# A fused streaming encoder layer: weights stored by chunk, a third casting engine, and a new order for all engines

## What was changed

The host lays the weights out as 25 blocks of 128 x 2048, so that each partition of a chunk is one run of 8 KB (before: runs of 2 KB or 4 KB). GpSimd takes a quarter of the casts. The first six chunks are issued by ScalarE and the others by SyncE (before: by SyncE and ScalarE). The projections of h and c come ahead of a, in the order of the weights and of the work. `make_plan` gets new lengths, due times, predecessors and offsets, other times for the first four tiles and the last two, and treats DMA queues as rings that share the transfer engines. ScalarE begins with one activation of one column. The body of each unit stays as it is.

```diff
+CAST_BY = [("DVE", "ACT", "DVE", "POOL")[i % 4] if i < 64 else ("ACT", "DVE", "POOL", "DVE")[i % 4] for i in range(NW)]
...
-KINDS = ("q", "k", "v", "a", "h", "c", "b", "z")
+KINDS = ("q", "k", "v", "h", "c", "a", "b", "z")
...
-PERIOD = 26.0
-
-LENGTH = {"X": 0.6, "P": 1.78, "S": 0.55, "V": 0.35, "st": 0.1, "wo": 1.75, "g": 1.75, "p": 0.45,
-          "sqx": 1.05, "scx": 1.05, "q": 0.5, "k": 0.5, "a": 0.5, "h": 0.5, "z": 0.5, "vf": 0.5, "sqc": 0.55, "sqa": 0.6, "e": 0.77, "sqm": 1.05, "scm": 1.05, "t": 0.5, "sqf": 1.05,
-          "xT": 1.1, "mask": 0.4, "tab": 4.5, "v": 0.6, "sa": 0.63, "u": 0.65, "taps": 3.3, "b": 0.63, "sz": 1.3, "m": 0.77, "y": 1.6, "rd": 0.12, "ys": 0.5, "m1": 0.72, "gm": 0.68, "fin": 1.2,
-          "rx": 1.0, "hist": 0.3, "rr": 1.0, "rm": 1.0, "gx": 1.28, "rf": 1.0, "pT": 0.65, "gf": 3.0, "ck": 0.7, "cv": 0.7,
-          "x": 0.5, "Tx": 1.25, "TP": 1.2, "Ty": 1.2, "Tm": 1.25, "ystore": 0.5, "ko": 0.5, "vo": 0.5, "co": 0.5, "vn": 1.2}
+PERIOD = 25.97
+
+FIRST = {"q": (28.86, 17.06), "k": (34.02, 4.83), "v": (20.89, 12.56), "a": (39.35, -1.22), "h": (38.41, 14.3), "c": (23.88, 13.39), "b": (66.52, -4.15), "z": (34.64, -9.69), "S": (27.35, 24.44), "st": (66.62, 1.21), "wo": (71.67, 7.65), "g": (93.53, 9.14)}
+THEN = {"q": -4.66, "k": -2.37, "h": 4.48, "c": 9.84, "v": 14.66, "a": 15.54, "b": 17.84, "z": 20.86, "S": 15.78, "st": 34.78, "wo": 52.38, "g": 69.22}
+APART = -6.9, 5.74
+AFTER_S = 6.28
+SECOND, RAMP = 93.3, 32.51
+
+CAST_DUE = 22.1, 13.61
+LOADER = "SP"
+
+LAST = {31: (-2.82, 9.91, 31.1), 32: (-16.72, 24.62, -10.72)}
+
+SLACK = {"x": 0, "ystore": 0, "Tx": 4.32, "fin": 1.09, "sqx": 4.02, "scx": 0.09, "TP": 0, "Tm": 0.92}
+
+LATE = {"x": -29.23, "sqx": -14.31, "rx": -23.83, "scx": -21.36, "Tx": -15.2, "q": 8.66, "k": 6.85, "v": 2.34, "a": -0.95, "sa": -4.99, "h": 14.19, "u": -7.48, "b": 5.07, "z": -11.93, "sz": -2.84, "sqc": -0.99, "y": 9.52, "sqa": 2.99, "rd": 3.42, "rr": 2.31, "ys": 20.78, "Ty": -9.94, "sqm": 13.73, "rm": 15.48, "scm": 9.14, "Tm": 10.98, "sqf": -2.15, "rf": 22.03, "fin": 28.36, "ystore": 4.64, "m1": 8.59, "t": -1.18, "gm": 3.23, "gx": -13.49, "m": 3.93, "e": 5.57, "TP": 8.78, "hist": 5.56, "taps": 7.19, "pT": -18.51}
+AHEAD, LAG, EARLY = 24.1, 0.14, 2.44
...
-def arrival(c):
-
-    return (7.5, 12.0, 16.5, 20.5, 25.5, 28.5)[c] if c < 6 else 28.5 + 3.1 * (c - 5)
...
-        t = {"q": 13.0 + 2.6 * n, "k": 21.5 + 1.8 * n, "v": 31.0 + 1.8 * n, "a": 36.5 + 12.0 * n}
-        t.update({k: 46.0 + 4.0 * i + 10.5 * n for i, k in enumerate(("h", "c", "b", "z"))})
-        score, apart, stat, wo, g = 28.5 + 14.4 * n, 3.6, t["z"] + 6.5, 78.0 + 10.0 * n, 95.0 + 14.0 * n
...
+        t = {k: first + more * n for k, (first, more) in FIRST.items()}
+        score, apart, stat, wo, g = t["S"], APART[0], t["st"], t["wo"], t["g"]
...
-        b = 94.0 + 30.0 * min(n - GROUP, 2) + PERIOD * max(n - GROUP - 2, 0)
-        t = {k: b + PERIOD / 8 * i for i, k in enumerate(KINDS)}
-        score, apart, stat, wo, g = b + 11.3, PERIOD / 4, b + 32.0, b + 53.5, b + 70.0
+        b = SECOND + RAMP * min(n - GROUP, 2) + PERIOD * max(n - GROUP - 2, 0)
+        early = LAST.get(n, (0.0, 0.0, 0.0))
+        t = {k: b - early[0] + THEN[k] for k in KINDS}
+        score, apart, stat, wo, g = b + THEN["S"] - early[1], APART[1], b + THEN["st"] - early[0], b + THEN["wo"] - early[2], b + THEN["g"] - early[2]
...
+def cast_before(n):
+
+    return [("W", max(i for i in range(n) if CAST_BY[i] == e), 0) for e in ("DVE", "ACT", "POOL")]
...
-        out = [("Tx", n, 0), ("xT", n, 0), ("P", n - 1, j), ("W", W_IN[j] - 1, 0), ("W", W_IN[j] - 2, 0)]
-        if j in "hcbz":
-            out.append(("P", n, KINDS[KINDS.index(j) - 1]) if j != "h" else ("P", n - 1, "z"))
+        out = [("Tx", n, 0), ("xT", n, 0), ("P", n - 1, j), *cast_before(W_IN[j])]
+
+        out += {"q": [("S", n - XT, 3)], "k": [("S", n - 2, 3)], "v": [("V", n - 2, 3)], "a": [("V", n - 2, 3), ("P", n, "c")], "h": [("P", n - 1, "c")], "c": [("P", n, "h"), ("P", n - 3, "z")], "b": [("P", n, "c"), ("P", n - 1, "z")], "z": [("wo", n - 2, 1)]}.get(j, [])
+
+        if j == "z":
+            out += [("P", n, k) for k in KINDS if k != "z"]
...
-    return [("g", n, j), ("pT", n, 0), ("W", W_P - 1, 0)]
-
-
-def make_plan(ahead=6.0, lag=0.12):
+        return [("Tm", n, 0), ("p", n, 0) if j else ("p", n - 1, 1), ("gx", n - 2, 1), *cast_before(W_G)]
+    return [("g", n, j), ("pT", n, 0), *cast_before(W_P)]
...
-        work["W", i, 0] = ("DVE" if i % 2 else "ACT", (0.45 if i < 64 else 0.75) if i % 2 else (0.65 if i < 64 else 1.1), [("W", i - 2, 0), ("L", c, 0)], arrival(c) + 2.0, arrival(c))
+        work["W", i, 0] = (CAST_BY[i], {"DVE": 0.47, "ACT": 0.7, "POOL": 1.4}[CAST_BY[i]] * (1.0 if i < 64 else 1.7), [("L", c, 0)] + [("W", max((b for b in range(i) if CAST_BY[b] == CAST_BY[i]), default=-1), 0)], CAST_DUE[0] + CAST_DUE[1] * c, 0.0)
...
-    begin = [("x", 0, 0), ("L", 0, 0), ("x", 1, 0), ("L", 1, 0), ("x", 2, 0), ("L", 2, 0), ("x", 3, 0), ("L", 3, 0), ("rel", 0, 0), ("L", 4, 0), ("L", 5, 0)]
+
+    begin = [("x", 0, 0), ("x", 1, 0), ("x", 2, 0), ("x", 3, 0), ("rel", 0, 0)]
...
-    for c in range(6, NCHUNK):
-        work["L", c, 0] = ("ACT", 0.5, [("L", c - 1, 0)] + [("W", i, 0) for i in range(NW) if CHUNK_OF[i] == tenant(c)], arrival(c) - 9.0, 0.0)
-    work["tab", 0, 0] = ("DVE", LENGTH["tab"], [("rel", 0, 0)], 26.0, 23.0)
+    for c in range(NCHUNK):
+        work["L", c, 0] = (LOADER if c >= 6 else "ACT", 0.45, [("W", i, 0) for i in range(NW) if CHUNK_OF[i] == tenant(c)], c - 40.0, 0.0)
...
+    def transfers(until):
+
+        nonlocal clock
+        busy = [r for r in rings.values() if r]
+        t = min([coming[0][0]] if coming else [], default=1e9)
+        if busy:
+            t = min(t, clock + len(busy) * min(left[r[0]] for r in busy))
+        if t > until or t == 1e9:
+            return False
+        for r in busy:
+            left[r[0]] -= (t - clock) / len(busy)
+        clock = max(clock, t)
+        for r in busy:
+            if left[r[0]] < 1e-6:
+                u = r.pop(0)
+                landed(u, t + AFTER + (1.4 if u[0] == "pT" else 0.0))
+        while coming and coming[0][0] <= t:
+            _, u = coming.pop(0)
+            left[u] = TRANSFER[u[0]] * (min(u[1] + 1, 5) / 5 if u[0] == "TP" else 1.0)
+            rings[work[u][0]].append(u)
+        return True
...
+        if u[0] in TRANSFER:
+            coming.append((t + min(BEFORE, work[u][1]), u))
+            coming.sort()
+        else:
+            landed(u, free[engine])
...
-            chunks += [(w_in, d, 4, COL[k], 512) for d in (0, 4)]
...
-            E.wait_ge(s_wact, (n + 1) // 2)
-            E.wait_ge(s_wdve, n // 2)
+            E.wait_ge(s_wact, CAST_BY[:n].count("ACT"))
+            E.wait_ge(s_wdve, CAST_BY[:n].count("DVE"))
+            E.wait_ge(s_wpool, CAST_BY[:n].count("POOL"))
 
         def load(E, c):
 
-            b = tenant(c)
-            if b is not None:
-                wait_weights(E, NW - CHUNK_OF[::-1].index(b))
-            source, d, count, c0, width = chunks[c]
-            E.e.dma_start(out=place_of(c).rearrange("p (d c) -> p d c", c=width),
-                          in_=source[128 * d:128 * d + 128 * count, c0:c0 + width].rearrange("(d p) c -> p d c", p=128)).then_inc(s_wst[PLACE[c]], 16)
+            if tenant(c) is not None:
+                wait_weights(E, NW - CHUNK_OF[::-1].index(tenant(c)))
+            E.e.dma_start(out=place_of(c), in_=wa[128 * c:128 * c + 128, :]).then_inc(s_wst[PLACE[c]], 16)
...
+            ACT.wait_ge(s_cst, 1)
+            S_.activation(out=gt[:, 0, 0:1], in_=cst[:, 0:1], func=AF.Square)
...
+            def cast(i):
+                dst, gain, d = weights[i]
+                POOL.wait_ge(*landing(i))
+                if gain == "p":
+                    G_.tensor_scalar(out=dst, in0=stage(i), scalar1=0.5, scalar2=None, op0=ALU.mult).then_inc(s_wpool, 1)
+                    return
+                POOL.wait_ge(s_g32, 2)
+                if gain in "yg":
+
+                    wait_weights(POOL, 64 if gain == "y" else W_OUT)
+                g = {"q": gq, "in": gin, "y": gy, "g": gple}[gain]
+                G_.tensor_scalar(out=dst, in0=stage(i), scalar1=g[:, d:d + 1], scalar2=None, op0=ALU.mult).then_inc(s_wpool, 1)
...
+                if what == "W":
+                    cast(n)
...
+    rows = lambda w: w.reshape(-1, 128, w.shape[1])
+    chunks = [rows(f(w_in)[0])[d:d + 4, :, COL[k]:COL[k] + 512] for k in KINDS for d in (0, 4)]
+    chunks += [rows(f(w)[0])[d:d + 2] for w in (w_out, w_ple_proj, w_ple_gate) for d in range(0, f(w).shape[1] // 128, 2)]
+    wa = np.concatenate([c.transpose(1, 0, 2).reshape(128, 2048) for c in chunks])
+    shared = dict(wa=wa, final_norm=f(final_norm), rel=rel)
...
```

More of the change, by code:

```diff
@@ L43, in wait_ge @@
             self.e.wait_ge(sem, n)
-PERIOD = 26.0
-LENGTH = {"X": 0.6, "P": 1.78, "S": 0.55, "V": 0.35, "st": 0.1, "wo": 1.75, "g": 1.75, "p": 0.45,
```

(93 more changed lines are left out.)

39 lines of the change are left out of this document (13 added, 26 removed), and 4 rows, old and new, of the table LENGTH.

## What the kernel has to compute

```python
def prompt_layer(x, p, ...):          # sample_layer: the same with cached keys, values, conv rows
    xn = rmsnorm(x, norm_in)
    h, bg, cg, zc, q, k, v, za = split(xn @ w_in)              # 1024 -> 8 x 512
    u = cg * h
    yc = bg * short_conv(u, conv_w) * silu(zc)                 # 3 causal taps
    s = q . k_band / 8 + rel_bias                              # own chunk of 64 + 8 before it
    ya = (softmax(s) . v_band) * silu(za)                      # 8 heads of 64
    x = x + concat(rmsnorm(yc), rmsnorm(ya)) @ w_out
    gate = sigmoid(rmsnorm(x, ple_norm) @ w_ple_gate)
    return x + gate * (p @ w_ple_proj), k_state, v_state, conv_state
# outputs: rmsnorm(x, final_norm), newest k and v rows, newest conv rows
```

## The kernel as it stood

| | kernel before |
|---|---|
| median of 3 runs | 1063.27 us |
| the profiled execution's own time | 1057.13 us |
| its span on the slowest core | 1056.1 us |
| TensorE matmuls busy | 914.2 us (87%) |
| VectorE, ScalarE, GpSimd busy | 652.7, 588.8, 230.2 us |
| DMA | 134.64 MB, mean 127 GB/s |
| spans of the 8 cores | 1044.9 to 1056.1 us |

### Profiler output for the unedited kernel

One profiled execution on the slowest core, in us unless ns is written; L12 is line 12 of the kernel. 1 busy time (PEld: TensorE's weight loads), 2 busy tenths in 40 slices (PEclk: granted clock), 3 DMA queues, 4 the chain that ended last, 5 costly groups with the idle time before them and its releaser, 6 DMA issues.

```text
span 1056.1 us, 31909 instructions; the slowest of 8 cores (1044.9 to 1056.1 us)
## 1 busy us (share of the span) xinstructions
PE 914.2 (87%) x11880; PEld 638.4 (60%) x11880; DVE 652.7 (62%) x1265; ACT 588.8 (56%) x1174; POOL 230.2 (22%) x411
## 2 busy tenths in 40 slices
PE   2685779899889998999999899999998999999663
PEld 2543665566556666666666666666676766667431
DVE  2446675577646666776677666766665776677441
ACT  4365454665546556666666566555565666655232
POOL 1001013322302222222222222221221222222132
PEclk9786789999989999999999999999998999999777
DMA  8789863555785675666667666756655666556751
GB/s 263 253 232 207 221 145 81 105 132 119 107 148 114 117 119 104 116 114 113 115 113 124 93 105 113 118 110 108 114 109 109 111 135 127 112 103 109 131 81 51
DMA packets 279401, 134.64 MB, mean 127 GB/s; under 512 B 253264, under 2 KB 257744, under 8 KB 279248
## 3 DMA queue, kind: packets, MB, share of 16 engines
q1 hardware_dynamic: 265616, 106.31, 52.4%
q10 hardware_dynamic: 7728, 19.92, 6.4%
q0 software_dynamic: 5904, 6.36, 4.6%
HBM read 57.61 MB, written 19.94 MB: 73 GB/s over the span
## 4 chain that ended last, share of the span: by engine, by line
PE 53%; DMA 19%; SPq 7%; DVE 7%; issue 6%; ACT 6%; POOL 1%; ACTq 0%; DVEq 0%; POOLq 0%
PE bk L508 24%; DMA PT<-Pe 10%; PE bk L602 10%; SPq L1093 5%; PE bk L592 4%; PE bk L589 4%; DMA late<-late 4%; DMA VC<-w_in 3%; PE bk L503 3%; PE bk L612 2%; PE pv L569 2%; ACT late L730 2%; DVE xr L920 2%; ACT Pe L724 2%; PE scores L539 2%
## 5 line engine op out<-in xcount | busy, mean ns | idle before, releaser
L508 PE MATMUL bk<-xsT,Win 128*128 128x128 bf16 x6336 | 401.7, 225 | 26.4 <-DVE ca L872 10.2
L508 PEld LDWEIGHTS bk<-xsT,Win 128*128 128x128 bf16 x6336 | 381.8, 101 | 49.8 <-issue 32.5
L724 ACT ACTIVATE Pe<-scores,nm 128x640 bf16<-128x640 f32 (+5 forms) x264 | 198.6, 755 | 89.8 <-DVE nm L888 81.8
L888 DVE TENSOR_REDUCE nm<-scores 128x1 f32<-128x640 f32 (+5 forms) x264 | 195.5, 775 | 71.9 <-PE scores L546 68.2
L602 PE MATMUL bk<-Wg,late 128*128 128x512 bf16 x528 | 131.8, 395 | 19.1 <-DMA late<-late 18.8
L503 PE MATMUL bk<-Win,xsT 128*128 128x512 bf16 x528 | 128.1, 388 | 2.2 <-ACT Win L647 2.2
L1027 POOL TENSOR_TENSOR xr<-xr,gt 128x512 f32<-128x512 f32 x66 | 84.0, 1272 | 76.0 <-DVE gt L932 75.0
L569 PE MATMUL pv<-V,PT 128*128 128x64 bf16 x1200 | 57.1, 195 | 44.9 <-DMA PT<-Pe 44.9
L994 POOL TENSOR_TENSOR st<-st,cst 128x1 f32<-128x1 f32 x99 | 20.9, 211 | 337.3 <-ACT late L730 189.4
L602 PEld LDWEIGHTS bk<-Wg,late 128*128 128x128 bf16 x528 | 48.9, 101 | 74.9 <-issue 29.2
L569 PEld LDWEIGHTS pv<-V,PT 128*128 128x128 bf16 x1200 | 48.1, 99 | 57.7 <-issue 50.0
(11 more groups left out here) (117 smaller groups left out, 1037.6 us busy)
## 6 DMA issues: line engine op xcount, KB each, us to landing
xr<-xa SPq DMA_DIRECT2D x33, 512.0 KB, 3.6
ya<-xr SPq DMA_DIRECT2D x33, 512.0 KB, 2.7
PT<-Pe SPq DMA_TRANSPOSE x264, 2.9
Wout<-w_in ACTq DMA_DIRECT2D x4, 1024.0 KB, 11.5
Wg<-w_in ACTq DMA_DIRECT2D x4, 1024.0 KB, 9.7
pT<-pa POOLq DMA_DIRECT2D x33, 64.0 KB, 3.2
Wout<-w_in SPq DMA_DIRECT2D x2, 1024.0 KB, 12.5
Wg<-w_in SPq DMA_DIRECT2D x2, 1024.0 KB, 26.4
```

The source lines that it names most:

```text
L508: i = T_.matmul(bank[:, 128 * j:128 * j + 128], lhsT=Win[:, d, f:f + 128], rhs=X[:, d, :], start=(d == 0), stop=(d == 7), skip_group_check ...
L724: S_.activation(out=Pe[:, j % 2, e, lo:hi], in_=scores_ps[:, e, lo:hi], func=AF.Exp, bias=nm[:, n % 2, h:h + 1], accum_out=su[:, n % 2, h: ...
L888: V_.tensor_reduce(out=nm[:, n % 2, h:h + 1], in_=scores_ps[:, e, keys_from(n):keys_to(n)], axis=mybir.AxisListType.X, op=ALU.max, negate= ...
```

## A guess before measuring

TensorE was taken to bound the middle, with both ends starved and the start hanging on DMA. Gains of 7, 9, 7, 12 and 3 us make 38 us, less 5 us overlap: 1063 - 33 = 1030 us, range 1008 to 1053 us.

## On the chip

Change in run time: -5.6%.

The changed kernel takes 1003.52 us (median) against 1061.59 us for the kernel before, a ratio of 0.9438 with a 95% interval of 0.9392 to 0.9484. The profiled execution took 998.8 us with a span of 997.8 us on its slowest core; the kernel before had 1057.13 us and 1056.1 us.

What follows compares the result with a forecast made beforehand.

Steps and rivals of the forecast that it cites:

- the term for the middle: Between 160 and 950 us: reordered projections and the transposes' places save a quarter of 48.0 us idle, 12 us.
- the largest named wait: In the middle: TensorE's wait for PT, the transposed probabilities, 21.0 us in 600 us.
- The 5 us taken off for gains that overlap: Whole kernel: 5 us deducted from the summed 38 us because some gains overlap, leaving 33 us.
- The start: Up to 160 us: 7 us of 30.7 us idle, 9 us of 27.6 us idle, and 7 us of clock.
- the named causes: At the start: 8 KB runs, later loads on SyncE's queue, GpSimd casts, fewer gaps raising the clock; 7, 9, 7 us.
- the prediction's own sum: From 54 to 160 us: low clock costs 78.4 x (0.98 - 0.79) = 15 us, about half returns, 7 us.
- The strongest way to the other side: Transposes behind 1 MB chunks, 0.8 us waits in 28 middle tiles: 22 us lost, near 1069 us; slower 0.09.
- The end: Last stretch, 35.5 us idle: pulling the last two tiles forward takes 3 us.

## Afterwards

### Why the prediction missed, and what the runs showed in its place

**The main cause: the new order of all engines took nearly all of TensorE's waits out of the steady middle.** In the middle of the kernel before, TensorE was idle for 24.1 us of the 400 us from 400 to 800 us, and the period, the time from one tile to the next, was 28.16 us. After the change it was idle for 2.5 us, and a tile took 26.59 us. The stretch from tile 4's final norm to tile 28's became 33.9 us shorter, of the 58.3 us between the profiled spans. The sharpest proof is the changed kernel with one unit moved on TensorE. The V unit multiplies the softmax of a pair of heads by the values, and it needs the transposes of that softmax, which are DMAs. The new order leaves 8.1 to 11.3 us of matmul work between a tile's last scores and its last V unit, so that the transposes can land. With that unit of tiles 8 to 30 back at 7.1 to 8.1 us and everything else kept, the kernel took 1039.31 us instead of 1003.52 us, the period was 28.26 us, and TensorE waited 33.4 us for these transposes in 600 us, where the changed kernel had 3.2 us.

The reading of this is a closed loop from tile to tile. It runs from a tile's scores over the row maxima, the exponentials and the transposes to the last V unit, and on TensorE through its fixed order to the next tile's scores. What the first part takes beyond the work ordered beside it is then lost in every tile. A second loop would run over VectorE's convolution taps and the banks, the accumulation buffers that TensorE fills and VectorE reads. For the first, the moved unit is good evidence: 1.4 us more of waiting a tile, and 1.7 us more of period. That the other losses form such loops too is an argument from the periods of these runs and from waits that come 15 to 25 times in some 21 tiles; no run isolates it.

**What was predicted and went wrong: the term for the middle.** The prediction took TensorE's 48.0 us of idle time between 160 and 950 us as the most that could be won there and gave the orders a quarter of it, 12 us; no row stood behind the quarter. They gave back 33.9 us, nearly three times as much. Of this, 22.2 us is idle time (42.0 us between the two final norms before, 19.9 us after). The other 11.8 us is busy time of TensorE, 646.3 us before and 634.5 us after, which the prediction had held fixed; part of it is the granted clock (0.99 before and 1.00 after in tiles 8 to 28), the rest is open. The direction and the largest named wait were right; the size was not, and with it the total: 1003.5 us lies below the range of 1008 to 1053 us around 1030 us. The 5 us taken off for gains that overlap can't be tested by these parts, since times between landmarks add up to the whole in any case; but the whole was far more than the 33 us that were left of the sum.

**A wait in the list is not a price.** The prediction named the 21.0 us in which TensorE waited for the transposed probabilities. Moving the last V unit later in the kernel before, behind one more projection, cut this wait to 1.1 us, and the kernel took 1063.69 us against 1059.36 us: the wait for VectorE's gate product, 19.0 us, took its place. Moving that product ahead of the taps as well removed the second wait, and the kernel took 62 us more than the kernel before (1122.3 us against 1060.19 us): the taps now came later, and with them the read of a bank that projection z needs, 50.1 us of waiting in 600 us. With more idle time the granted clock fell as well, from 0.99 to 0.95 in tiles 8 to 28; the same matmuls were busy for 25.7 us longer there, nearly half of the 54.0 us that this stretch lost. So in the old order something else, over VectorE and the banks by these waits, held TensorE back as much as the transposes did. The Trainium skill, on the page Perfetto Trace Analysis, section Optimization Strategy, says to find the gaps of the engine in question, see which semaphore they wait on, and have that dependency start sooner or complete faster. In these two runs one such step at a time did not shorten the kernel, although each removed the gap that it aimed at. The same section says that consistent bubbles can mean too little SBUF or PSUM for the next tile. In the kernel before, 7.5 us of TensorE's waits in 600 us were for one of its three PSUM banks; after the change none of that wait was left, with the same three banks in another order.

**No ingredient of the plan carries the middle alone.** With the old spacing of the due times and the old offsets, laid over the new sequence of projections and under the new lengths and DMA rings, the kernel took 1092.49 us. With the new due times and offsets, but the old lengths and landing times from tile 8 on, the kernel took 1060.76 us, no better than the kernel before. With the conv inputs back behind the gate's projection, planned anew, it took 1080.85 us. In all three the middle was slower than in the kernel before: 29.3 to 29.7 us a tile against 28.16 us. So these runs do not price an ingredient; they show that a greedy plan is a function of all its numbers together. Why the new numbers fit is only in part known. The old plan reckoned with a transpose landing 1.2 us after an issue of 1.2 us, 2.4 us in all, while the profile has 2.9 us from issue to landing for the median one; the new plan's numbers add up to about 3 us.

**The start: near in size, wrong in cause.** Predicted were 23 us: 16 us of less idle time and 7 us by a higher clock. Measured were 19.1 us up to tile 4. The nearness is in part luck, since none of the named causes is borne out. The prediction credited the 8 KB runs of the weights. With the old runs of 2 and 4 KB and all else changed the kernel took 1002.86 us, the same. With the casts back on two engines it took 1006.85 us, 3.3 us more, which is within the scatter. The granted clock from 54 to 160 us did rise, from 0.79 to 0.94, so more of this stretch ran at 2.4 GHz and less at 1.2 GHz, and TensorE was idle for 16.6 us of it after 27.6 us. But the clock by itself won little. In the two kernels above that differ from the kernel before only from tile 6 on (the last V unit moved, alone and with the gate product), it was 0.87 and 0.86 in this stretch; by the prediction's own sum 0.08 more clock is some 6 us, and tile 0's final norm came only 1.2 and 0.8 us earlier than in the kernel before, where in the changed kernel it came 18.9 us earlier. The runs and the casts came off one at a time and not together, and the issue of the chunks by SyncE was not undone alone; what is left for the start is the order of the first tiles or that change of queues, and neither was isolated. As to queues, the Trainium skill (DMA: Bandwidth & Descriptors, section Issuing engines are not separate DMA queues) states that transfers issued from different engines run on the same 16 DMA engines and interleave. The traces here agree as far as they go: the rate over the first 54 us was 257 GB/s after and 255 GB/s before, although every chunk changed its issuer.

**The strongest way to the other side did not come.** It had transposes stuck behind the 1 MB chunks and a new wait in every tile. In the first 100 us, while chunks were landing, the median transpose of probabilities took 8.0 us from issue to landing, 7.1 us before; so they were slow, but not much slower. In the first 160 us TensorE waited 1.3 us for them, 12.6 us before. But the size given to new waits, 0.8 us a tile, was no exaggeration: other orders of the same units took 1.7 to 4.3 us more a tile than the new one.

**The end** gave 5.3 us where 3 us were expected. No run isolates it.

### What to carry to other kernels

When the bottleneck engine shows gaps in every round of a steady stage, compare the period with the engine's own work per round: here 28.16 us, with 26.7 us of it busy, before the change, and 26.59 us with 26.3 us after it. That difference is about what a better order can win, and the list of waits does not tell how it is shared. A worse order can lose more than that, and its gaps can cost clock as well. Change the order of all engines together, from durations and landing times that the trace shows, and then test a suspected unit by moving it the wrong way in the good order; moving it the right way in the bad one may show nothing.

### What the runs showed of the hardware that was not expected

A cast on GpSimd is slow. A cast of 128x1024 float32 to bf16 took 2.85 to 3.06 us on GpSimd and 1.14 us on ScalarE. VectorE's same cast took 0.74 us where it only touched the end of GpSimd's, and 1.36 us inside one (timeline of the kernel after):

```profile
106.74 3.00 POOL L1125 TENSOR_SCALAR Wg<-VC,g 128x1024 bf16<-128x1024 f32 x1 [2.31 <-DMA VC<-wa]
109.61 0.74 DVE L862 TENSOR_SCALAR Wg<-VC,g 128x1024 bf16<-128x1024 f32 x1
...
118.12 2.85 POOL L1125 TENSOR_SCALAR Wg<-VC,g 128x1024 bf16<-128x1024 f32 x1 [1.51 <-DMA VC<-wa]
118.42 1.36 DVE L862 TENSOR_SCALAR Wg<-VC,g 128x1024 bf16<-128x1024 f32 x1
```

It is not so each time. Beside GpSimd's cast at 98.81 us VectorE made two, and the first took 0.74 us and the second 1.51 us. With the casts on ScalarE and VectorE alone, VectorE's four casts into `Wg` took 0.75 us each. Whether this is part of why a third casting engine bought so little was not tested.

VectorE's taps show the same, tile after tile. In the kernel before with the V unit moved and the gate product ahead of the taps, GpSimd's addition of 1.26 us into `xr` started within 0.01 us of a tap in 16 of the 19 tiles from 300 to 900 us. That tap took 1.42 us and no longer about 0.34 us, and its group of four 2.2 us. In the other three tiles the addition fell elsewhere and the group took 1.14 us:

```profile
413.42 1.14 DVE L874 SCALAR_TENSOR_TENSOR ca<-u,sml,ca 128x128 f32<-128x128 f32 x4
...
568.79 2.21 DVE L874 SCALAR_TENSOR_TENSOR ca<-u,sml,ca 128x128 f32<-128x128 f32 x4
568.80 1.26 POOL L1035 TENSOR_TENSOR xr<-xr,gt 128x512 f32<-128x512 f32 x1
```

So an order decides also which instructions of two engines fall beside each other. It does not explain that kernel's slowness by itself: in those three tiles projection z waited 2.6 us for its bank all the same.
